# Gate and up products of 256 columns on split column groups, with the partial sums added and turned by a folding matrix, in a mixture-of-experts stage

## What was changed

Gate and up are formed in products of 256 columns instead of 128. A column group holds 32 slots by 256 columns; there are two halves of the 512 columns, and for each half the even chunks of the contraction are summed on one column group and the odd chunks on another. A 128x64 matrix `fold`, a new constant, both adds the two partial sums and turns the result: the gate sums are copied to SBUF by ScalarE and the up sums by VectorE, two products for each bring them through `fold` into the second half of their bank, silu and the product of gate and up then work on the turned values and write `hiddenT` directly. The identity transpose and the copy behind it go. Gate always uses bank 2 and up bank 3, where before an expert had one of the two for both. The down product reads `hiddenT` in the new column order.

```diff
--- before.py
+++ after.py
@@ -57,7 +57,7 @@
 
 _WIDTHS = dict(ident=P, gain_mix=CHUNKS, gain_ffn_gather=CHUNKS, gain_ffn_router=CHUNKS, q_gain=1, k_gain=1, eps=1,
                bias=GROUPS + EXPERTS, first8=GROUPS, first64=EXPERTS, slot=SLOTS, round_start=MAX_ROUNDS, earlier=P // 2,
-               logmult=SEQ, router=CHUNKS * P)
+               logmult=SEQ, fold=2 * SLOTS, router=CHUNKS * P)
 COLS, _at = {}, 0
 for _name, _w in _WIDTHS.items():
     COLS[_name] = (_at, _at + _w)
@@ -110,6 +110,7 @@
         slot=np.tile(np.arange(SLOTS), (P, 1)),
         round_start=np.tile(SLOTS * np.arange(MAX_ROUNDS), (P, 1)),
         earlier=two_byte(np.triu(np.ones((P, P), np.float32), 1)),
+        fold=np.kron(np.eye(2), np.tile(np.eye(SLOTS), (2, 1))),
     )
 
 
@@ -195,6 +196,8 @@
             return slot_raw[p % W_SLOTS] if p < W_PAIRS - MIX_PAIRS else out1_raw[:, p - (W_PAIRS - MIX_PAIRS), :, :]
 
         x2T = smalls[:, scratch_at:scratch_at + D].rearrange("p (c s) -> p c s", c=CHUNKS)
+        gate_part = smalls[:, scratch_at:scratch_at + 2 * P]
+        up_part = smalls[:, scratch_at + 2 * P:scratch_at + 4 * P]
         N_PROB = 6
         prob = region_h[:, 0:N_PROB * 512].rearrange("p (b n) -> p b n", b=N_PROB)
         probT = region_h[:, N_PROB * 512:REGION].rearrange("p (b n) -> p b n", b=2)
@@ -209,7 +212,6 @@
         pick_gated = region_k.rearrange("p (b t s) -> p b t s", b=16, t=TILES)[:, 10:12]
         spread = region_k.rearrange("p (b t s) -> p b t s", b=16, t=TILES)[:, 12:14]
         hidden_gate = region_k[:, 14 * 512:14 * 512 + P]
-        hidden = region_k[:, 14 * 512 + P:14 * 512 + 2 * P]
         hiddenT = region_k[:, 14 * 512 + 2 * P:14 * 512 + 3 * P]
 
 
@@ -359,8 +361,10 @@
         up_psum = sem("up_psum")
         silu_done = sem("silu_done")
         hidden_done = sem("hidden_done")
-        hiddenT_psum = sem("hiddenT_psum")
-        hiddenT_done = sem("hiddenT_done")
+        gate_copied = sem("gate_copied")
+        up_copied = sem("up_copied")
+        gateT_psum = sem("gateT_psum")
+        upT_psum = sem("upT_psum")
         spread_psum = sem("spread_psum")
         spread_done = sem("spread_done")
         down_psum = sem("down_psum")
@@ -816,6 +820,13 @@
             passes = pe.value_load(counts_i[0:1, 0:1], min_val=ITERS, max_val=ITERS * MAX_ROUNDS)
             pe.wait_ge(first_half_in, 3 * 16)
 
+            def fold_parts(part, to):
+
+                for c in range(2):
+                    last = mm(to[:, 2 * P + c * 2 * SLOTS:2 * P + (c + 1) * 2 * SLOTS], part[:, c * P:(c + 1) * P],
+                              const("fold"), start=True, stop=True)
+                return last
+
             def expert_pass(it, first_turn):
 
                 for u in range(ITER):
@@ -849,15 +860,16 @@
                     for what, n in enumerate((n_gate, n_up)):
                         wait_landed(n)
                         for k in range(CHUNKS):
-                            for j in range(FQ):
-                                last = mm(bank[2 + u % 2][SLOTS * j:SLOTS * (j + 1), what * P:(what + 1) * P],
+                            for h in range(2):
+                                row = SLOTS * (2 * h + k % 2)
+                                last = mm(bank[2 + what][row:row + SLOTS, 0:2 * P],
                                           xT[:, b, k, SLOTS * e:SLOTS * (e + 1)],
-                                          ring[:, piece_of(n, first_turn), k * FF + j * P:k * FF + (j + 1) * P],
-                                          start=(k == 0), stop=(k == CHUNKS - 1))
+                                          ring[:, piece_of(n, first_turn), k * FF + h * 2 * P:k * FF + (h + 1) * 2 * P],
+                                          start=(k < 2), stop=(k >= CHUNKS - 2))
                         last.then_inc((gate_psum, up_psum)[what], 1)
 
-                    pe.wait_ge(hidden_done, done + 1)
-                    tr(bank[4][:, 0:P], hidden, ident).then_inc(hiddenT_psum, 1)
+                    pe.wait_ge(gate_copied, done + 1)
+                    fold_parts(gate_part, bank[2]).then_inc(gateT_psum, 1)
                     if e == 1:
                         pe.wait_ge(pickg_done, sets + 1)
                         pe.wait_ge(added, done * 2 + 4)
@@ -865,13 +877,17 @@
                             last = tr(bank[5][:, t * P:(t + 1) * P], pick_gated[:, b, t, :], ident)
                         last.then_inc(spread_psum, 1)
 
-                    pe.wait_ge(hiddenT_done, done + 1)
+                    pe.wait_ge(up_copied, done + 1)
+                    fold_parts(up_part, bank[3]).then_inc(upT_psum, 1)
+
+                    pe.wait_ge(hidden_done, done + 1)
                     wait_landed(n_down)
                     pe.wait_ge(y_done_act, done + 1)
                     pe.wait_ge(y_done_dve, done + 1)
                     for j in range(FQ):
                         for q in range(4):
-                            last = mm(bank[6][SLOTS * q:SLOTS * (q + 1), 0:256], hiddenT[:, SLOTS * j:SLOTS * (j + 1)],
+                            at = 2 * SLOTS * (j % 2) + SLOTS * (j // 2)
+                            last = mm(bank[6][SLOTS * q:SLOTS * (q + 1), 0:256], hiddenT[:, at:at + SLOTS],
                                       ring[:, piece_of(n_down, first_turn), j * D + q * 256:j * D + (q + 1) * 256],
                                       start=(j == 0), stop=(j == FQ - 1))
                     last.then_inc(down_psum, 1)
@@ -1066,10 +1082,10 @@
                     b, e = divmod(u, SET)
                     done = it * ITER + u
                     sets = it * 2 + b
-                    act.wait_ge(up_psum, done + 1)
-                    fn(hidden_gate, bank[2 + u % 2][:, 0:P], ACT.Silu).then_inc(silu_done, 1)
-                    act.wait_ge(hiddenT_psum, done + 1)
-                    fn(hiddenT, bank[4][:, 0:P], ACT.Copy).then_inc(hiddenT_done, 1)
+                    act.wait_ge(gate_psum, done + 1)
+                    fn(gate_part, bank[2][:, 0:2 * P], ACT.Copy).then_inc(gate_copied, 1)
+                    act.wait_ge(gateT_psum, done + 1)
+                    fn(hidden_gate, bank[2][:, 2 * P:3 * P], ACT.Silu).then_inc(silu_done, 1)
                     if e == 1:
                         act.wait_ge(spread_psum, sets + 1)
                         fn(spread[:, b].rearrange("p t s -> p (t s)"), bank[5][:, :], ACT.Copy
@@ -1364,8 +1380,11 @@
                     for half in range(2):
                         dve.wait_ge(combine_psum, done * 2 + half + 1)
                         add_back(e, half, COMBINE_BANK[half]).then_inc(added, 1)
+                    dve.wait_ge(up_psum, done + 1)
+                    ve.tensor_copy(up_part, bank[3][:, 0:2 * P]).then_inc(up_copied, 1)
                     dve.wait_ge(silu_done, done + 1)
-                    ve.tensor_tensor(hidden, hidden_gate, bank[2 + u % 2][:, P:2 * P], ALU.mult
+                    dve.wait_ge(upT_psum, done + 1)
+                    ve.tensor_tensor(hiddenT, hidden_gate, bank[3][:, 2 * P:3 * P], ALU.mult
                                      ).then_inc(hidden_done, 1)
                     dve.wait_ge(down_psum, done + 1)
                     for q in range(2, 4):
```

## The program it belongs to

```python
D_MODEL = 1024; SEQ = 512; N_EXPERTS = 64; EXPERT_FF = 512; TOP_K_IN_GROUP = 2

def expert_block(args):
    xb, e = args
    return (jax.nn.silu(xb @ w_gate[e]) * (xb @ w_up[e])) @ w_down[e]
...
h = rms_norm(x, norm_mix[layer])
x = x + dilated_attention_mixer(h, attn_w_in[j], attn_q_norm[j], attn_k_norm[j], attn_w_out[j])
h = rms_norm(x, norm_ffn[layer])
x = x + hierarchical_moe(h, moe_w_group[layer], moe_b_group[layer], moe_w_expert[layer],
                         moe_b_expert[layer], moe_w_gate[layer], moe_w_up[layer], moe_w_down[layer])
```

## The kernel as it stood

| what | value |
|---|---|
| time, median of 3 runs | 1236.61 us (1235.6 to 1238.57) |
| profiled execution: its time, its span | 1237.22 us, 1235.1 us |
| mean granted TensorE clock | 0.941 of full speed |
| PE matmul busy | 985.8 us (80%), 13378 instructions |
| DVE, ACT, POOL busy | 371.7, 260.4, 93.9 us |
| HBM read, written | 424.62 MB, 2.10 MB |

### Profiler output for the unedited kernel

How to read it: one execution, slowest core, us unless ns; L and a number is a source line. 1 busy time by engine, 2 the same in 40 slices (tenths; PEclk the granted TensorE clock), 3 DMA queues, 4 the chain that set the end, 5 groups by cost and what they waited for, 6 DMA issues and landing times.

```text
span 1235.1 us, 30106 instructions
## 1 busy us (share of the span) xinstructions
PE 985.8 (80%) x13378; PEld 710.8 (58%) x13378; DVE 371.7 (30%) x870; ACT 260.4 (21%) x630; POOL 93.9 (8%) x95
## 2 busy tenths in 40 slices
PE   8999999998997667677677777777777587668777
PEld 7777777776665545454454554554555455445454
DVE  5666446446222212121212121221222121212123
ACT  7445554454111101110111101111101110111010
POOL 0001443441000000000000000000000000000000
PEclk9999999998999998999989999998998998979898
DMA  8212124508999999999999999999999999999983
GB/s 305 103 69 68 70 77 196 205 13 322 427 426 426 427 426 426 426 426 426 427 426 425 426 428 425 425 426 428 425 426 426 427 425 426 426 427 425 425 379 157
DMA packets 36101, 428.82 MB, mean 347 GB/s; under 512 B 3968, under 2 KB 4096, under 8 KB 11008
## 3 DMA queue, kind: packets, MB, share of 16 engines
q1 hardware_dynamic: 35968, 426.73, 82.4%
HBM read 424.62 MB, written 2.10 MB: 345 GB/s over the span
## 4 chain that ended last, share of the span: by engine, by line
PE 46%; DMA 44%; issue 4%; DVE 3%; ACT 3%; SPq 0%; DVEq 0%
DMA ring<-w_down 41%; PE bank L853 8%; PE bank L874 6%; PE bank L812 6%; PE bank L807 6%; PE bank L560 4%; PE bank L562 4%; PE bank L561 4%; DMA ring<-w_up 2%; PE bank L639 1%; PE bank L652 1%; PE bank L668 1%; PE bank L715 1%; PE bank L777 1%; DVE slot_lo L1097 1%
## 5 line engine op out<-in xcount | busy, mean ns | idle before, releaser
L853 PE MATMUL bank<-ring,regions 128*32 128x128 f32 x8192 | 252.2, 277 | 67.5 <-DMA ring<-w_up 61.5
L853 PEld LDWEIGHTS bank<-ring,regions 128*32 128x32 f32 x8192 | 220.5, 111 | 134.3 <-DMA ring<-w_up 72.5
L874 PE MATMUL bank<-ring,regions 128*32 128x256 f32 x2048 | 163.4, 465 | 90.0 <-DMA ring<-w_down 70.5
L874 PEld LDWEIGHTS bank<-ring,regions 128*32 128x32 f32 x2048 | 80.0, 128 | 146.6 <-issue 101.5
L812 PE MATMUL bank<-regions 128*128 128x512 f32 x272 | 137.0, 630 | 28.3 <-issue 28.3
L807 PEld LDWEIGHTS bank<-regions 128*128 128x128 f32 x1024 | 129.3, 205 | 35.0 <-issue 35.0
L807 PE MATMUL bank<-regions 128*128 128x128 f32 x1024 | 141.5, 295 | 0.0
L1372 DVE COPY regions<-bank 32x256 f32<-32x256 f32 x128 | 54.3, 424 | 289.1 <-PE bank L874 288.3
L1070 ACT ACTIVATE regions<-bank 128x128 f32<-128x128 f32 x64 | 17.7, 277 | 540.9 <-PE bank L853 540.9
L1354 DVE TENSOR_TENSOR regions<-regions,bank 128x512 f32<-128x512 f32 x136 | 93.3, 687 | 70.5 <-PE bank L812 68.8
L1368 DVE TENSOR_TENSOR regions<-regions,bank 128x128 f32<-128x128 f32 x64 | 18.4, 287 | 290.8 <-ACT regions L1070 290.8
(11 more groups left out here) (147 smaller groups left out, 828.1 us busy)
## 6 DMA issues: line engine op xcount, KB each, us to landing
ring<-w_gate SPq DMA_DIRECT2D x64, 2048.0 KB, 37.1
ring<-w_up SPq DMA_DIRECT2D x63, 2048.0 KB, 36.6
ring<-w_down SPq DMA_DIRECT2D x62, 2048.0 KB, 35.3
ring<-w_pairs SPq DMA_DIRECT2D x24, 512.0 KB, 4.2
ring<-w_down SPq DMA_DIRECT2D x4, 1024.0 KB, 7.2
ring<-x_turned SPq DMA_DIRECT2D x8, 256.0 KB, 6.9
ring<-w_pairs SPq DMA_DIRECT2D x8, 256.0 KB, 7.0
regions<-x SPq DMA_DIRECT2D x4, 512.0 KB, 11.0
```

The source lines that it names most:

```text
L853: last = mm(bank[2 + u % 2][SLOTS * j:SLOTS * (j + 1), what * P:(what + 1) * P], xT[:, b, k, SLOTS * e:SLOTS * (e + 1)], ring[:, piece_of( ...
L874: last = mm(bank[6][SLOTS * q:SLOTS * (q + 1), 0:256], hiddenT[:, SLOTS * j:SLOTS * (j + 1)], ring[:, piece_of(n_down, first_turn), j * D ...
```

## On the chip

Change in run time: -0.52%.

| | before | after |
|---|---|---|
| time, median (lowest to highest) | 1236.19 us (1233.68 to 1238.57), 7 runs | 1229.72 us (1228.61 to 1230.73), 7 runs |
| ratio after to before | | 0.9948, 95% interval 0.9936 to 0.996 |
| span of the profiled execution | 1235.1 us | 1227.9 us |
| PE matmul busy, instructions | 985.8 us, 13378 | 1024.1 us, 9730 |
| DVE and ACT busy | 371.7 and 260.4 us | 398.9 and 277.6 us |

The change makes the kernel 0.5% faster, some 6.5 us, although TensorE, VectorE and ScalarE all have more to do.

What follows compares the result with a forecast made beforehand. The prediction took the expert weight transfers to bound the kernel, so only fewer instruction fetches would save time: 1236.6 - 1.4 = 1235.2 us, range 1232.8 to 1238.2 us.

Steps and rivals of the forecast that it cites:

- What sets the time: Expert stage: weight transfers at 426 GB/s set the pace, 14.8 us an expert against about 10.7 us for TensorE.
- The first release of a ring piece: Start of the expert stage: claimed to stay at 300.22 us, since the gate product ends no sooner.
- TensorE's own part: TensorE's work per expert: hardly moves, about 3.8 us for gate and up; any gain becomes idle time before the next landing.
- the new chain to down: From the end of up to the start of down: three links instead of four, some 0.15 us an expert less.
- the price of the instruction stream: Instruction fetches on the DMA engines, 7.4 us: about 114 of 430 instructions an expert go, up to 1.9 us, 1.4 counted.
- The slower side: Work behind the last landing: lower clock or delay from added copies and folds costs 3 us, about 1239.5 us; chance 0.09.

## Review

### Why the prediction was wrong

The prediction was 1235.2 us, 1.4 us less than before and within the noise. The time was 1229.72 us against 1236.19 us before, 0.5% faster. The mechanism was the right one; the size of its one term was not.

**What sets the time.** It said that the transfers of the expert weights set the pace and that TensorE's gain or loss becomes idle time. That held: the DMA engines move 426 GB/s in both kernels while PE went from 147 to 155 busy us in 200. With half of the gate and up chunks left out of the kernel before, PE was busy 923.9 us instead of 985.8 us and the ratio to the kernel before was 0.9961, no better than the changed one's 0.9948 with PE busy 1024.1 us. The first release of a ring piece came 2.0 us behind the start of gate in both kernels, as the prediction said.

**TensorE's own part.** It said that gate and up would hardly move, at about 3.8 us an expert; they took 3.66 us against 3.70 us. It said that the new chain to down would be 0.15 us shorter; it is 0.2 us longer (5.32 us from the start of gate to the start of down, before 5.12 us). It counted a copy, a fold and a product and gave a size to the copy alone (0.4 us; it took 0.42 us); the folds of gate and up are 1.28 us of TensorE's work together, and VectorE's product waits 0.82 us for them. This miss did not lengthen the transfers: the DMA engines that were not held up by instructions ended after 897.3 us, before after 897.0 us.

**The step that failed: the price of the instruction stream.** The prediction saw the right term, 114 instructions an expert fewer to fetch, and mis-sized it. TensorE's instructions are fetched in blocks of 16 KB; from 300 us on there are 106 before and 76 after, 30 fewer. The prediction took the fetches' share of all sixteen DMA engines, 0.8% of 920 us, and a quarter of it, up to 1.9 us, of which it counted 1.4 us without saying why. The term measured 5.5 us, from the first release of a ring piece to the last landing (918.6 us before, 913.1 us after), three times the 1.9 us and four times the 1.4 us, for two reasons:

- The fetches are not spread over sixteen engines. Each load of 2 MB gives sixteen completion signals, read as one from each DMA engine. Eight of them fall behind load by load, until the last signal of the last load comes 21.6 us behind the first (15.8 us after the change). A matrix can be used only when its last share is there, so the late half sets the time and the average over sixteen hides it by a factor of two.
- A block costs more than its own time. In the trace's packet records of the kernel before, from 400 to 1200 us, a block of 16 KB takes 1.07 us, and 93 weight packets, for 92 blocks, take 1.11 us instead of the usual 0.61 us; 91 of the blocks have such a packet right behind them. Together that is 1.07 + 0.50 = 1.57 us, and the signals say the same: (21.6 - 15.8) us over 30/8 blocks is 1.55 us each. The Trainium skill, in "DMA: Bandwidth & Descriptors", section "Queues, rings and completion order", says that each DMA engine takes turns between its queues packet by packet. The trace fits this in so far as one weight packet per block is slowed, and no other; how much an engine moves for one queue before it turns to the next, no run here shows.

1.9 us x 2 x 1.57/1.07 is 5.6 us, close to the 5.5 us measured; straight from the blocks, 30/8 x 1.57 us is 5.9 us. The medians differ by 6.5 us, and the interval of the ratio allows 4.9 to 7.9 us; the traces explain 5.5 us of it, and the rest is no larger than the scatter of one kernel's executions.

**The main cause, as the runs show it.** The gain is the 114 TensorE instructions an expert that need not be fetched, and not the wide products or their fewer weight loads as such. With small products that bring 112 instructions an expert back and cost TensorE 0.7 us of waiting time, the changed kernel took 1235.81 us, a ratio of 1.0004 (0.9987 to 1.002) to the kernel before. The kernel before with 128 instructions an expert left out and its products still 128 columns wide took 1229.96 us, ratio 0.9961 (0.9947 to 0.9976). The number of blocks and the time from first release to last landing move together in these four kernels: 75 and 913.2 us, 76 and 913.1 us, 106 and 918.6 us, 106 and 918.8 us. The early eight engines end after 897.0 to 897.3 us in all four, so the whole difference lies with the late eight. The kernel before with 112 instructions more an expert took 1241.55 us, ratio 1.0046 (1.0029 to 1.0063), with 129 blocks and 925.3 us; there the early engines too ended 4.4 us later, as TensorE held up the releases for a while near 380 us, so that only part of this step is due to the blocks.

The Trainium skill, in "Runtime: NRT & Kernel Launch", section "Instruction fetch mechanics", says that instructions are fetched in 16 KiB blocks and that crossing a block costs one tail-bump, "mostly hidden". The block size agrees for TensorE (1.98 MB in 121 packets). The cost does not agree: in this kernel, which is bound by its transfers, each block delays one of eight DMA engines by 1.55 us and is not hidden, and the measurement decides.

**The slower side.** It feared a lower clock in the tail. From the last down product to the end of the span it is 16.2 us in both (1235.1 - 1218.91 and 1227.9 - 1211.70), so nothing of this happened.

**What stays open.** The trace does not name the DMA engine of a packet. That eight engines fetch TensorE's blocks in turn, and that they are the late ones, is concluded: the durations of the 92 blocks from 400 to 1200 us repeat with period eight (a block differs from the eighth before it by 3 ns in the median, from nearer ones by 13 to 48 ns), eight signals of each load are late, and the lag matches the number of blocks. No kernel was run that changes the weight loads into TensorE and keeps the number of instructions; the small products carry weight loads too. That the instructions count rests on three things: one weight packet is slowed per block while all others take 0.614 us in the mean, in the kernel before, the changed one and the one with small products alike; 114 no-ops of TensorE an expert, which load no weights, brought the changed kernel from 90 to 121 blocks, the number of the kernel before; and with 38 no-ops of SyncE behind each load, TensorE's program untouched, 69 more blocks of 8 KB, all held up on one DMA engine, made the last landing 35.9 us later (the kernel took 1263.92 us, ratio 1.0235 to the kernel before). The TensorE no-ops themselves made TensorE the limit (1640.61 us), so their time says nothing on the blocks.

### What to carry to other kernels

Where a kernel is bound by its transfers, look not at the DMA share of the stage but at its end: a stretch at half rate, or at a sixteenth, before the last landing means that some of the DMA engines are late, and their extra work, not the average, sets the time. Instructions are such work: count the bytes of instructions that a loop executes, and make instructions larger and fewer, even where the engine that runs them has time to spare. The size is modest: here 30 blocks of 16 KB fewer gave 5.5 us of 1236 us. Do not pad the engine that issues the loads with many small instructions.

### What the runs showed of the hardware that was not expected

- TensorE's instructions come in blocks of 16 KB over queue 8, apparently through eight of the sixteen DMA engines in turn, and each block costs its engine 1.55 us; the other eight stay within 2.1 us of each other over 920 us.
- SyncE's come in blocks of 8 KB over queue 14, apparently all through one DMA engine: with 72 blocks in 920 us that engine was 28.3 us behind at the last load, with fifteen engines within 2.1 us, and the last landing came 35.9 us later.
- A no-op of TensorE took 61 ns, far more than a small product: 28 products with their weight loads, 112 instructions, took 0.7 us.
- The late engines catch up where the stream has gaps: with TensorE setting the pace the sixteenth signal came 1.0 us behind the first.
